# Hybrid attention and DeltaNet layer on one core: first halves of three tiles' output projection placed behind attention, the last conv piece split over ScalarE and GpSimd, a second bank area for the second pair's logits, one VectorE step placed after the gate

## What was changed

- The last piece (192 columns) of the last conv channel group leaves VectorE: ScalarE makes the three tap products, GpSimd adds them.
- The second pair's logits go to the upper four PSUM banks, so its `dots` waits for no reduction; the third waits for the first pair's alone; the first use of the ring of banks waits for the second pair's.
- The spread `d` stands behind the gate `g` in its slot, ahead of it before.
- For tiles 5, 6 and 8 the first output half over the four attention row chunks is computed in slots 14 to 19 (`ea` chunks 2 and 3, `eb` chunks 0 and 1) and added to the residual (`ef`); their own slots keep twelve of sixteen matmuls. Rows, residual and weights for that are loaded sooner. Tile 2's attention rows wait for tile 8's early half, whose buffer they use.

```diff
+EARLY_HALF = [5, 6, 8]
+REC_EH = [(["v"], []), ([], ["os"]), ([], []), (["p2"], ["g"]), (["pa"], ["yt", "ks"]), (["c", "pb"], []),
+          (["p4", "p5", "f0"], []), (["p6", "p7", "f1"], [])]
+PIECE = {**{f"p{q}": (q // 2 % 2, [4 * (q // 4) + 2 * (q % 2), 4 * (q // 4) + 2 * (q % 2) + 1]) for q in range(8)},
+         "pa": (1, [2]), "pb": (1, [3])}
+HALF_AT = {14: (99, 5, "ea"), 15: (2, 6, "ea"), 16: (2, 5, "eb"), 17: (1, 6, "eb"), 18: (0, 8, "ea"), 19: (1, 8, "eb")}
...
-            [(LAST_TILE, "g"), (LAST_TILE, "p0")], [(LAST_TILE, "yt"), (LAST_TILE, "p1"), (LAST_TILE, "c")]] + [
-            [(LAST_TILE, stage)] for stage in ("p2", "p3", "p4", "p5", "f0", "p6", "p7", "f1")]
+            [(LAST_TILE, "g"), (LAST_TILE, "p2")], [(LAST_TILE, "yt"), (LAST_TILE, "p3"), (LAST_TILE, "c")]] + [
+            [(LAST_TILE, stage)] for stage in ("p4", "p5", "f0", "p6", "p7", "f1")]
...
-        order.extend((t, "d") for t in older if stage_at(t, slot) == "y16")
+        at = len(order)
         rec(1)
+        at += at < len(order) and order[at][1] == "g"
+        order[at:at] = [(t, "d") for t in older if stage_at(t, slot) == "y16"]
         order.extend((t, "rb") for t in [1, *range(3, NT)] if FIRST[t] == slot + 1)
+        if slot in HALF_AT:
+            at, t, stage = HALF_AT[slot]
+            order[at:at] = [(t, stage)] + [(t, "ef")] * (stage == "eb")
...
-            return (512 if KEYS[BLOCK[p // HP]] <= 512 else 1024) * par
+            return 2048 * (p == 1) + (512 if KEYS[BLOCK[p // HP]] <= 512 else 1024) * par
...
                 if i == NB - 1:
-                    load_out(0, 2, 5)
                     load_rows(2)
+                    load_out(0, 2, 5, s_we)
+                    sp.wait_ge(s_oo, 16 * (NB - 2))
+                    load_early_rows(5)
+                    load_early_rows(6)
                     load_rows(3)
+                    load_early_residual(5)
+                    load_early_residual(6)
                 if i:
                     sp.wait_ge(s_on, i)
                     sp.dma_start(oa_d[BLOCK[i - 1]], oA).then_inc(s_oo, 16)
+                if i == NB - 1:
+                    load_out(0, 1, 2)
             sp.wait_ge(s_on, NB)
             sp.dma_start(oa_d[BLOCK[NB - 1]], oA).then_inc(s_oo, 16)
-            load_out(0, 0, 2)
+            load_out(0, 0, 1)
+            load_early_rows(8)
+            load_early_residual(8)
             load_out(1, 1, 5)
...
+                if t == 2:
+                    sp.wait_ge(g_pe, PE(EARLY_HALF[2], "early"))
                 sp.dma_start(yA[u % 2], oa_d[u].rearrange("p (m t) -> p m t", m=4)).then_inc(s_yc[u % 2], 16)
...
+                if p == 0:
+                    pool.wait_ge(s_tap, CONV_POOL + 4)
+                    for k in range(CONV - 1):
+                        pool.wait_ge(s_prod, 6 * CONV_POOL + k + 1)
+                        if k:
+                            pool.wait_ge(s_cvL, k)
+                        nc.gpsimd.tensor_tensor(staging[:, REST_LO:REST_HI], staging[:, REST_LO:REST_HI],
+                                                rest_prod[:, k, :], ALU.add).then_inc(s_cvL, 1)
...
+            for k in range(CONV - 1):
+                A(rest_prod[:, k, :], conv[:, 11, 1 + k + REST_LO:1 + k + REST_HI], ACT.Copy,
+                  scale=cw[:, 1 + k, 11:12]).then_inc(s_prod, 1)
...
-            for n, (m, lo, hi) in enumerate([(10, 0, T)] + [(11, lo, hi) for lo, hi in CHUNKS[11]]):
+            for n, (m, lo, hi) in enumerate([(10, 0, T)] + [(11, lo, hi) for lo, hi in CHUNKS[11][:2]]):
...
+                    elif stage == "ef":
+                        dve.wait_ge(g_pe, PE(t, "early"))
+                        dve.wait_ge(s_eh[t], 16)
+                        V.tensor_tensor(half0[t], ps[:, early_bank(t), :], half0[t], ALU.add).then_inc(g_dve, 1)
...
             def fill(what, k):
                 c = AT_RING[what, k]
+                if c == 0:
+                    pe.wait_ge(s_red, 4)
...
-                if p:
-                    pe.wait_ge(s_red, 2 * p)
+                if p > 1:
+                    pe.wait_ge(s_red, 2 * p if p > 2 else 2)
...
+                    elif stage in ("ea", "eb"):
+                        if stage == "ea":
+                            pe.wait_ge(s_ey[t], 16)
+                        if stage == "ea" and t == EARLY_HALF[0]:
+                            pe.wait_ge(s_we, 16)
+                            pe.wait_ge(g_dve, DV(0, "ttf8"))
+                        if stage == "eb" and t == EARLY_HALF[0]:
+                            pe.wait_ge(s_w[0], 16 * (2 + 3))
+                        if stage == "ea" and t == EARLY_HALF[2]:
+                            pe.wait_ge(g_dve, DV(EARLY_HALF[0], "early"))
+                        for k in (2, 3) if stage == "ea" else (0, 1):
+                            ins = mm(ps[:, early_bank(t), :], yE[t][:, k, :], wslot[:, 0, k, :], start=k == 2, stop=k == 1)
+                        if stage == "eb":
+                            ins.then_inc(g_pe, 1)
...
-                            ins = mm(ps[:, 6 + half_, :], y, wslot[:, half_, k, :], start=k == 0, stop=k == 7)
+                            ins = mm(ps[:, 6 + half_, :], y, wslot[:, half_, k, :], start=k == (0 if half_ else begun), stop=k == 7)
```

More of the change, by code:

```diff
@@ L121, in rec @@
             for t in range(NT):
-                k, plan = slot - RECUR[t], REC_AT if t else REC_0
+                k, plan = slot - RECUR[t], REC_EH if t in EARLY_HALF else REC_AT if t else REC_0
                 if 0 <= k < len(plan):
@@ L146, in pe_steps @@
 def pe_steps(t, stage):
-    return {"nat": ["kn", "vn"], "os": ["o"] * (t > 0) + ["s"] * (t < NT - 1), "p5": ["out0"], "p7": ["out"],
+    return {"nat": ["kn", "vn"], "os": ["o"] * (t > 0) + ["s"] * (t < NT - 1), "p5": ["out0"], "p7": ["out"], "ea": [], "eb": ["early"], "ef": [],
             "f0": [], "f1": [], "c": [], "d": [], "g": [], "rb": []}.get(stage, [] if stage[0] == "p" else [stage])
@@ L159, in dve_steps @@
             "os": (["s0", "s1", "s2", "s"] if t else ["s"]) if t < NT - 1 else [], "g": ["y0", "y1", "y2", "y"],
-            "f0": ["out0"], "f1": ["out"]}.get(stage, [])
+            "f0": ["out0"], "f1": ["out"], "ef": ["early"]}.get(stage, [])
 def act_steps(t, stage):
@@ L292, in hybrid @@
         yT = late.pop(0).rearrange("p (k t) -> p k t", k=4)
+        half0 = {5: early.pop(0), 6: early.pop(0), 8: late.pop(0)}
+        yE = {5: early.pop(0).rearrange("p (k t) -> p k t", k=4), 6: early.pop(0).rearrange("p (k t) -> p k t", k=4),
+              8: yA[1]}
         xres = [tmp[:, 1024 * j:1024 * j + 1024] for j in range(2)]
@@ L366, in hybrid @@
             "chan_done", "chan_ready", "pads_zero", "conv_first_tap", "conv_products", "conv_sums_pool", "conv_sums_dve", "conv_ready"))
+        s_cvL = sem("conv_sums_last_piece")
         s_S, s_red, s_far, s_P, s_mbn, s_ring, s_rd, s_ra, s_o, s_on, s_ri, s_zr = (sem(n) for n in (
@@ L374, in hybrid @@
         s_rvd, s_rvl = sem("row_factors_stored"), [sem("row_factors_in0"), sem("row_factors_in1")]
+        s_ey, s_eh = ({t: sem(f"{n}{t}") for t in EARLY_HALF} for n in ("early_rows_in", "early_residual_in"))
+        s_we = sem("out_weights_early")
         g_pe, g_dve, g_act, g_pool = sem("gdn_pe"), sem("gdn_dve"), sem("gdn_act"), sem("gdn_pool")
@@ L421, in place, with early_bank @@
             return (2, 3) if t == 0 else (2 * (t % 2), 2 * (t % 2) + 1)
+        def early_bank(t):
+            return 6 if t == EARLY_HALF[1] else 7
         def level_banks(t):
@@ L510, in conv_sum @@
             return (s_cvP, 6 * (m + 1)) if m < CONV_POOL else (s_cvD, 3)
+        REST_LO, REST_HI = CHUNKS[11][2]
+        rest_prod = areaW[:, 0:(CONV - 1) * (REST_HI - REST_LO)].rearrange("p (k t) -> p k t", k=CONV - 1)
         H2 = T // 2
@@ L604, in _, with load_out @@
                 sp.dma_start(bias[:, h, :], src).then_inc(s_bias, 16)
-            def load_out(half_, lo, hi):
+            def load_out(half_, lo, hi, arrived=None):
                 src = w_out[0].rearrange("(k p) n -> p k n", p=128)[:, lo:hi, 512 * half_:512 * half_ + 512]
-                sp.dma_start(wslot[:, half_, lo:hi, :], src).then_inc(s_w[half_], 16)
+                sp.dma_start(wslot[:, half_, lo:hi, :], src).then_inc(arrived or s_w[half_], 16)
             def load_rows(t):
@@ L618, in load_rows, with load_early_rows, load_early_residual @@
                                  src[c].partition_broadcast(128)).then_inc(s_rvl[t % 2], 16)
+            def load_early_rows(t):
+                sp.dma_start(yE[t], oa_d[t - 1].rearrange("p (m t) -> p m t", m=4)).then_inc(s_ey[t], 16)
+            def load_early_residual(t):
+                sp.dma_start(half0[t], x2[128 * t - 128:128 * t, 0:512]).then_inc(s_eh[t], 16)
             sp.wait_ge(s_zo[0], 16 * NB)
@@ L669, in _ @@
                 sp.dma_start(zG[u % 2], zg_d[128 * u:128 * u + 128, :]).then_inc(s_zg[u % 2], 16)
+                if t == 2:
+                    sp.wait_ge(g_pe, PE(EARLY_HALF[2], "early"))
```

(43 more changed lines are left out.)

## What the kernel has to compute

```python
hn = _rms_norm(h, norm_gain)
proj = hn @ w_in
...
qkv = lax.conv_general_dilated(qkv, conv_w..., padding=[(CONV_WIDTH - 1, 0)], feature_group_count=3 * D_GDN)
qkv = jax.nn.silu(qkv)
...
logits = (jnp.einsum('bqhd,bqkhd->bqhk', qb, kg).astype(jnp.float32) * scale + bias)     # top-256 keys of each query
p = jax.nn.softmax(logits, axis=-1)
...
def step(S, xs):                                       # DeltaNet over the chunks
    v_new = u_i - jnp.einsum('bhcd,bhde->bhce', w_i, S)
    o = jnp.einsum('bhcd,bhde->bhce', qd_i, S) + jnp.einsum('bhcs,bhse->bhce', aqk_i, v_new)
    S = S * cd_i[..., None, None] + jnp.einsum('bhcd,bhce->bhde', kd_i, v_new)
    return S, o
...
o = _rms_norm(o, g_out) * jax.nn.silu(z)
y = jnp.concatenate([o_attn, o_gdn], axis=-1) @ w_out
return h + y
```

## Where the time went without the edit

| | before |
|---|---|
| time, median of 3 runs | 842.98 us (842.65 to 844.23) |
| time of the profiled execution | 844.19 us |
| its span | 842.5 us |
| TensorE busy | 804.9 us (96%) |
| VectorE busy | 599.4 us (71%) |
| ScalarE busy | 386.4 us (46%) |
| GpSimd busy | 253.0 us (30%) |
| granted TensorE clock, mean of the span | 0.984 |
| chain that ended last: share of TensorE | 86% |
| ScalarE at attention's start: the first pair's exponentials end | at 437.30 us |
| TensorE's waits for the gate ahead of `yt` (L1876 for L1433) | 3.5 us in 5 waits, longest 0.7 us |

### Profiler output for the unedited kernel

The page is one execution under the profiler, slowest core; times in us unless marked ns, Lnnn a source line. Parts: engine busy times, 40 slices in busy tenths (PEclk is TensorE's granted clock), DMA queues, the critical chain, the costliest instruction groups (busy, mean ns, idle before and its releaser), DMA issues.

```text
span 842.5 us, 16883 instructions
## 1 busy us (share of the span) xinstructions
PE 804.9 (96%) x6537; PEld 482.0 (57%) x6537; DVE 599.4 (71%) x1405; ACT 386.4 (46%) x1218; POOL 253.0 (30%) x254
## 2 busy tenths in 40 slices
PE   5999989999999999999979999999889999999998
PEld 2555434444445666666646667766675666566564
DVE  2353689999999999999966657667755765565541
ACT  3443677776693555554444455475420322122011
POOL 8000000000000464658844432246323342432310
PEclk9999999999999999999989999999969999999999
DMA  6262300003103002000020011313142311322011
GB/s 172 76 215 81 95 13 26 25 26 137 39 13 125 0 1 100 1 0 1 3 73 1 26 48 63 96 39 114 36 144 77 102 54 49 102 77 76 26 53 50
DMA packets 29508, 51.73 MB, mean 61 GB/s; under 512 B 3684, under 2 KB 11220, under 8 KB 29428
## 3 DMA queue, kind: packets, MB, share of 16 engines
q1 hardware_dynamic: 28884, 50.55, 18.1%
q0 software_dynamic: 544, 0.10, 0.3%
HBM read 40.11 MB, written 12.10 MB: 62 GB/s over the span
## 4 chain that ended last, share of the span: by engine, by line
PE 86%; DVE 5%; ACT 4%; issue 2%; POOL 2%; DMA 1%; DVEq 0%; ACTq 0%
PE ps L1685 20%; PE ps L1663 12%; PE ps L1894 11%; PE ps L1540 6%; PE ps L1734 5%; PE ps L1723 5%; PE ps L1705 4%; PE ps L1797 2%; PE ps L1637 2%; PE ps L1817 1%; PE ps L1591 1%; POOL areaH L765 1%; PE ps L1856 1%; DMA areaC<-in_x 1%; PE ps L1866 1%
## 5 line engine op out<-in xcount | busy, mean ns | idle before, releaser
L1201 DVE TENSOR_SCALAR_CACHE_REDUCE junk<-scores,iw 128x272 bf16<-128x272 f32 (+6 forms) x224 | 213.6, 954 | 8.2
L1685 PE MATMUL ps<-areaH,areaW 128*128 128x384 f32 (+4 forms) x576 | 168.1, 455 | 1.6 <-ACT areaQ L939 1.6
L1685 PEld LDWEIGHTS ps<-areaH,areaW 128*128 128x128 f32 x576 | 109.0, 190 | 60.6 <-issue 4.7
L751 POOL TENSOR_TENSOR staging<-staging,areaC 128x520 f32<-128x520 f32 x60 | 87.4, 1490 | 63.7 <-ACT areaC L977 63.7
L765 POOL TENSOR_TENSOR areaH<-areaQ,masks 128x512 f32<-128x512 f32 x37 | 45.2, 1227 | 90.8 <-PE ps L1817 82.6
L1018 ACT COPY scores<-ps 128x128 f32<-128x128 f32 x43 | 11.1, 261 | 114.1 <-PE ps L1817 114.1
L798 POOL TENSOR_TENSOR areaW<-scores,tmp 128x256 f32<-128x256 f32 (+1 forms) x64 | 44.8, 726 | 60.2 <-DVE small L1287 52.1
L1540 PE MATMUL ps<-areaW,areaH 128*128 128x460 f32 (+1 forms) x144 | 58.7, 562 | 2.0 <-DVE areaH L1123 1.9
L1894 PE MATMUL ps<-areaW,scores 128*128 128x512 f32 x128 | 59.2, 604 | 0.0
L977 ACT ACTIVATE areaC<-areaC,small 128x520 f32<-128x520 f32 x60 | 42.5, 724 | 31.3 <-POOL staging L751 31.3
L1663 PE MATMUL ps<-areaH,areaW 128*128 128x512 f32 x128 | 56.4, 594 | 0.0
(11 more groups left out here) (262 smaller groups left out, 1418.0 us busy)
## 6 DMA issues: line engine op xcount, KB each, us to landing
areaW<-in_w_in SPq DMA_DIRECT2D x5, 2048.0 KB, 8.1
areaH<-row_factor_scratch SPq DMA_DIRECT2D x18, 256.0 KB, 4.6
areaC<-in_x SPq DMA_DIRECT2D x8, 512.0 KB, 3.6
tmp<-in_x SPq DMA_DIRECT2D x8, 512.0 KB, 4.9
y<-tmp SPq DMA_DIRECT2D x7, 512.0 KB, 3.3
areaW<-in_w_out SPq DMA_DIRECT2D x3, 768.0 KB, 6.4
gate_a_scratch<-staging SPq DMA_DIRECT2D x8, 256.0 KB, 2.3
gate_g_scratch<-staging SPq DMA_DIRECT2D x8, 256.0 KB, 2.0
```

The source lines that it names most:

```text
L751: nc.gpsimd.tensor_tensor(sums, sums, prod, ALU.add).then_inc(s_cvP, 1)
L1201: tlink(V.tensor_scalar(junk[:, 0:n], scores[:, SC0[i]:SC0[i] + n], at, init, op, ALU.add, accum_out=cnt[:, i - 1:i]))
L1685: ins = mm(ps[:, n % 4, 0:hi - lo], wslot[:, g % 2, k, 128 * m:128 * m + 128], hT[:, k, lo:hi], start=k == 0, stop=k == KD - 1)
```

## Expected

The prediction took TensorE to bound the kernel where the change acts, with short waits. Its terms, -5 - 3 - 3.4 - 5.5 + 8 = -8.9 us, gave 834.0 us, range 827.5 to 839.5.

## Measured

Run time went down by 1.1%.

The changed kernel takes 833.5 us (median of 4 runs, 831.52 to 834.58) against 842.82 us (4 runs, 841.21 to 844.23) for the kernel before, measured beside it: 9.3 us less, ratio 0.9887 with an interval of 0.9862 to 0.9913. The profiled execution of the kernel before took 844.19 us, more than its median, so the two profiled spans are 10.7 us apart.

What follows compares the result with a forecast made beforehand.

Steps and rivals of the forecast that it cites:

- Attention's start: Where attention begins: with a free bank area the second and third `dots` need not wait, first turn at 437.3; minus 5 us.
- The spread behind the gate: Ahead of each `yt`: moving the 0.60 us spread behind the gate takes most of five 0.7 us waits; minus 3 us.
- The tail: Tiles' own slots up to the end: tile 8 sheds eight matmuls, minus 3.4 us; tiles 5 and 6 sixteen, minus 5.5.
- That VectorE may show: Slots of tiles 5 and 6: thinner slots may expose VectorE, so 5.5 us was counted of 6.9.
- The early halves behind attention: Behind attention: the 24 moved matmuls take 10.3 us at full clock; plus 8 us taken, undecided between two cases.
- if the clock holds: Behind attention: about 6 us of slow matmuls are regained and the early halves cost about 5 us with new waits.
- if it falls as before: Behind attention: the clock drops as in the kernel before and the early halves cost about 11 us.
- this amount, about 6 us: Behind attention: the time of slow matmuls regained if the fuller stretch keeps its clock, about 6 us.

## Afterwards

### Why the prediction was right

The prediction was 834.0 us with a range of 827.5 to 839.5, and 833.5 was measured. That the two are so near is partly luck. The terms summed to 8.9 us less; by the traces they came to 10.7 us less. One term was off by more than half (the early matmuls cost 4.4 us less than was taken), two smaller misses the other way (2.6 us together) cancel part of it, and the profiled spans differ by 1.4 us more than the medians.

**The main cause.** By the traces the 10.7 us between the two spans are three amounts. 4.0 us come at attention's start, where the second pair's logits no longer wait for a reduction: tile 2's first matmul group behind attention, `kk`, starts at 600.55 instead of 604.58. 3.06 us come from VectorE's spread (`d`), which now follows the gate of the output instead of delaying it. 3.6 us net come from the early halves, that is the first output half over the attention rows of tiles 5, 6 and 8, computed behind attention instead of at the tiles' own place: the tail is 7.3 us shorter by them and the stretch behind attention 3.65 us longer. That it is longer by so little is the clock's doing: the early matmuls kept TensorE at 2.4 GHz where it had run at 1.2 GHz for 13.7 us. Without the early halves the kernel took 836.76 us against 842.98 before and 833.5 with them; with the early halves alone 839.44 us.

**Attention's start: 5 us predicted, 4.0 measured.** The step was that the second and third logit groups (`dots`) need no longer wait for reductions, so the first turn comes when the exponentials are done, at 437.3. It came at 437.69 instead of 442.29, set free by ScalarE's exponential. The third `dots` did still wait, 1.03 us for the first pair's reduction, but it was done at 435.25, ahead of the turn, and so this cost nothing. Of the 1.0 us that is missing 0.4 is the exponentials themselves: ScalarE's table load ahead of them began at 434.58, at 434.24 before. The other 0.6 us went between the turn and `kk`. There the granted clock was 0.5 (1.2 GHz) from about 438.5 to 441.9, and a `dots` of 1.38 us took 2.40. That the clock cost the 0.6 us is likely and not shown alone: in a single execution with the last conv piece back on VectorE the clock stayed at 1.00 there, the first turn came at 437.63 and `kk` at 599.94, so that 4.6 of 4.7 us were left. Why the clock stayed up in that execution is open. The prediction did not ask which of the two parts, banks or conv piece, brings the start forward. That execution took 832.9 us, within the changed kernel's 831.52 to 834.58, and its table load began at 434.52: with the banks free the conv piece brought nothing, as GpSimd's sums ended no sooner for ScalarE than VectorE's.

**The spread behind the gate: 3 us predicted, 3.06 measured.** With all but the early halves in place the part behind tile 3's turns took 212.96 us against 216.02: 0.60 us, the spread's own time, for each of five `yt` (TensorE's turning of a tile's gated rows), and TensorE's five waits for the gate were gone.

**The tail: 8.9 us predicted (3.4 for tile 8, 5.5 for tiles 5 and 6), 7.26 measured.** 212.96 us without the early halves became 205.70 with them. Tiles 5 and 6 brought 4.65 us: from tile 4's `yt` to tile 7's it was 78.25 us (723.67 to 801.92) against 82.90 without the early halves. Tile 8 brought the other 2.6 and not 3.4. The instructions behind the last `yt` did take 8.60 us instead of 12.03. But the piece of the output projection that now stands in the gate's slot is the first of the second output half, and its bank is read by tile 7's last addition. TensorE's waits in the changed kernel behind tile 3's turns, all of them (line waited for: us in total, times, longest):

```profile
PE ps L1940 <- DVE areaH L1491: 1.9, 2, 1.0
PE ps L1971 <- DVE tmp L1525: 0.9, 1, 0.9
PE ps L1881 <- DVE scores L1451: 0.7, 1, 0.7
PE ps L1895 <- ACT scores L1076: 0.4, 1, 0.4
```

The second row is that bank: 0.9 us. The first is what tiles 5 and 6 cost: with their slots thinner by four matmuls each, TensorE waits twice for about 1.0 us for VectorE's gate ahead of `yt`; without the early halves these waits are not there. That VectorE may show had been counted, with 1.4 us of 6.9; it was 6.9 - 4.65 = 2.3.

**The early halves behind attention: 8 us predicted, 3.65 measured. This is the step that was off.** It was put as 5 us if the clock holds and 11 if it falls as before, and 8 was taken between them. The clock held: 1.00 from 604 to 627, where it had been 0.59 and 0.56. Three runs show that the early matmuls themselves hold it.
- Without them the clock fell at about 607.6, and the stretch was 21.90 us as before. The mean clock of the span was 0.986 to 0.988 in all five executions, against 0.995 to 0.998 in the four of the changed kernel.
- With them computed and thrown away the clock held and the stretch was 25.54 us. The mean clock was 0.996 to 0.998 in all ten executions.
- With the same matmuls and the same loads, but the matmuls placed later, so that TensorE's waits of up to 0.90 us ahead of 606 stayed empty, the clock fell and the stretch was 29.33 us.

Even two of the six pieces, eight instructions whose result nobody uses, held the clock and made the stretch 2.0 us shorter (19.91 us) than with no such work. The six pieces take 11.2 us of TensorE from their starts to the next group's, of which 3.65 show. TensorE's waits in the stretch went from 2.58 us (0.26, 0.90, 0.20, 0.72, 0.50) to 0.94 (0.26, 0.68), which is 1.6 us, and the other 11.2 - 3.65 - 1.6 = 5.9 us is the half-clock time regained. It fits the clock's own record: in the kernel before it was down from 612.4 to 626.1, and half of these 13.7 us less the waits in them (1.42) is 6.1 us. The prediction had named this amount, about 6 us. Its cost of 5 us for a clock that holds left out the 1.6 us of waits that the pieces fill and allowed 0.7 us for new waits that did not come; against that the pieces took 11.2 us and not 10.3.

The Trainium skill, page "TensorE: Matmul & The Clock Gate", section "What's actually happening", puts it as "the default state is throttled, and activity releases the throttle". The trace agrees with the direction: with the same chain of other instructions, more matmuls ahead of 610 meant clock 1.00 and fewer meant 0.5. It agrees also for the way back: in the stretch with the early halves placed late the clock returned after about 7 us, in the one without them, with waits of 0.2 to 0.7 us, after about 14.

An early piece also delays what stands behind it. The matmuls of tile 1's `x64` began 1.32 us after the group ahead of them when they waited for VectorE alone (603.52 to 604.84), and 2.28 us after it with a piece in between (603.92 to 606.20): the piece's 1.9 us cost 1.0 us and filled a wait of 0.9. So a piece is free only as far as it is no longer than the wait that it fills, and what it costs beyond that has to come back by the clock, as it did here. The same page of the Trainium skill, section "Step-by-step: what each phase is for", says that matmuls stay in program order, and the trace agrees with these numbers.

What stays open: which amount of work just holds the clock, why the waits of up to 0.92 us that came later, at 613 to 618 in the kernel with two thrown-away pieces, did not bring it down, and why in three of ten executions with the matmuls placed late the mean clock was as low as without them.

### What to carry to other kernels

Read the granted clock beside the busy time: a stretch of short waits on TensorE can cost twice, once for the waits and then for half-clock matmuls (here about 6 us in 22). Independent matmuls moved into those waits may cost a third of their own time (here 3.65 of 11.2 us), if they stand ahead of the point where the clock falls; the same matmuls, begun 8 us later (612.55 instead of 604.28), cost 3.8 us more in the stretch. When a piece is moved to fill a slot, look which bank it opens and who still reads it.

### What the runs showed of the hardware that was not expected

- Useless matmuls can shorten a stretch: with 3.8 us more of them 21.90 us became 19.91, as the clock stayed at 2.4 GHz.
- The clock fell without a single long wait on TensorE: in the kernel before it was busy for 5.26 of the 7 us from 604, and the clock fell at about 612, and no wait there was over 0.90 us.
- The clock was down for different times behind the same fall: for about 7 us in the kernel with the early halves placed late, where TensorE had almost no wait after the fall (one of 0.20 us), and for about 14 us in the kernels without early halves, with waits of 0.2 to 0.7 us.
